# Merge gates of a decoder block: one Sigmoid on ScalarE in place of Exp, an addition and a reciprocal

**Trace summary.** How to read it: one execution, slowest core, us unless ns; L and a number is a source line. 1 busy time by engine, 2 the same in 40 slices (tenths; PEclk the granted TensorE clock), 3 DMA queues, 4 the chain that set the end, 5 groups by cost and what they waited for, 6 DMA issues and landing times. The chain is left out here.

```text
span 2390.2 us, 30486 instructions
## 1 busy us (share of the span) xinstructions
PE 2088.2 (87%) x8850; PEld 1396.6 (58%) x8850; DVE 1299.6 (54%) x2400; ACT 764.6 (32%) x1374; POOL 233.8 (10%) x637
## 2 busy tenths in 40 slices
PE   1699999989899898999999799479999999999870
PEld 0376776758686586876666444345555555555440
DVE  5533553517564175669999832435445555544435
ACT  2233442426453264541121122113332233332213
POOL 1200000102121021210000001100000000000003
PEclk9799999898878988789999899679999999999885
DMA  7110110510000000025554442338999999999906
GB/s 258 45 27 18 44 26 18 176 27 10 9 1 1 4 7 18 10 62 136 154 132 132 124 161 69 124 141 320 348 347 350 360 346 347 347 346 349 358 34 220
DMA packets 236321, 358.89 MB, mean 150 GB/s; under 512 B 27201, under 2 KB 125513, under 8 KB 236113
## 3 DMA queue, kind: packets, MB, share of 16 engines
q1 hardware_dynamic: 222802, 308.18, 38.5%
q0 software_dynamic: 7200, 26.22, 2.9%
q10 hardware_dynamic: 6240, 23.60, 2.4%
HBM read 323.33 MB, written 34.64 MB: 150 GB/s over the span
## 5 line engine op out<-in xcount | busy, mean ns | idle before, releaser
L1968 DVE TENSOR_TENSOR w_down_lo<-room,w_down_hi 128x2048 fp32r<-128x2048 f32 x68 | 152.8, 2289 | 226.4 <-ACT w_down_hi L1890 226.2
L1815 PE MATMUL GP<-wgate,xT 128*128 128x512 f32 x544 | 249.4, 612 | 17.2 <-ACT xT L1877 7.0
L1821 PE MATMUL UP<-wup,xT 128*128 128x512 f32 x544 | 239.1, 592 | 0.0
L1815 PEld LDWEIGHTS GP<-wgate,xT 128*128 128x128 f32 x544 | 103.7, 195 | 147.4 <-issue 146.4
L1821 PEld LDWEIGHTS UP<-wup,xT 128*128 128x128 f32 x544 | 100.9, 190 | 115.3 <-issue 115.3
L579 PE MATMUL nsa_O<-nsa_v,nsa_PTh 128*128 128x128 f32 x528 | 148.0, 313 | 4.9 <-DVE nsa_PTl L657 4.3
L657 DVE TENSOR_TENSOR nsa_PTl<-nsa_T,nsa_PTh 128x512 fp32r<-128x512 f32 (+4 forms) x256 | 112.5, 460 | 55.8 <-ACT nsa_PTh L622 55.1
L580 PE MATMUL nsa_O<-nsa_v,nsa_PTl 128*128 128x128 f32 x528 | 142.5, 303 | 0.0
L622 ACT ACTIVATE nsa_PTh<-nsa_T 128x512 fp32r<-128x512 f32 (+4 forms) x256 | 99.1, 413 | 115.2 <-PE nsa_T L568 113.2
L1890 ACT ACTIVATE w_down_hi<-room 128x2048 fp32r<-128x2048 f32 x68 | 126.1, 1902 | 26.9 <-issue 15.2
L611 ACT ACTIVATE nsa_X<-nsa_X,nsa_low 128x64 f32<-128x64 f32 (+4 forms) x192 | 116.2, 605 | 51.7 <-DVE nsa_low L646 50.8
(11 more groups left out here) (351 smaller groups left out, 3994.9 us busy)
## 6 DMA issues: line engine op xcount, KB each, us to landing
wgate<-in_w_exp_gate_dram SPq DMA_DIRECT2D x34, 2048.0 KB, 14.8
wup<-in_w_exp_up_dram SPq DMA_DIRECT2D x34, 2048.0 KB, 19.7
room<-in_w_exp_down_dram SPq DMA_DIRECT2D x34, 2048.0 KB, 9.9
expert_rows<-mod_ffn ACTq DMA_DIRECT2D x34, 512.0 KB, 8.6
mg_wada<-in_w_ada_dram SPq DMA_DIRECT2D x32, 512.0 KB, 3.9
mix_wq<-in_w_in_dram SPq DMA_DIRECT2D x16, 512.0 KB, 4.2
expert_rows<-room SPq DMA_DIRECT2D x16, 512.0 KB, 7.6
w_mg<-in_w_in_dram SPq DMA_DIRECT2D x16, 512.0 KB, 6.2
```

The costliest lines, as they stand in the source:

```text
L1815: last = pe.matmul(GP[s][:, :], xT[s][:, k, :], w.gate[s][:, k, :], start=(k == 0), stop=(k == ND - 1))
L1821: last = pe.matmul(UP[:, :], xT[s][:, k, :], w.up[s][:, k, :], start=(k == 0), stop=(k == ND - 1))
L1968: dve.tensor_tensor(d_lo[:, ks, :], w.down[s][:, ks, :], d_hi[:, ks, :].bitcast(F32), ALU.subtract).then_inc(d_lo_done, 1)
```

**Starting point.**

| What | Value |
|---|---|
| Median time of 3 runs (lowest to highest) | 2385.97 us (2379.05 to 2391.08) |
| Span of the profiled execution | 2390.2 us |
| TensorE matmuls busy | 2088.2 us, 87% |
| VectorE busy | 1299.6 us, 54% |
| ScalarE busy | 764.6 us, 32% |
| Merge stage in the profile | about 1053 to 1364 us from the start |
| Merge: 16 additions / 16 reciprocals on VectorE | 11.0 us / 104.9 us |
| Merge: 32 Exp on ScalarE | 18.7 us |

**Computes.**

```python
D_MODEL = 1024
SEQ = 1024
...
h = rmsnorm(x, g_pre_mix[l]) * (1 + sc_m) + sh_m
proj = h @ w_in[l]
q_a, kv_a, gl_a, qkv_b, f_b, mg = jnp.split(proj, IN_SPLITS, axis=-1)
...
y_a = nsa_attention(q_a, kcmp, vcmp, kslc, vslc, kwin, vwin, g_a, ...)
y_b = forgetting_attention(q_b, k_b, v_b, f_b + b_forget[l])
g_merge_a, g_merge_b = jnp.split(jax.nn.sigmoid(mg), 2, axis=-1)
mixed = (g_merge_a * (y_a @ w_o_nsa[l]) + g_merge_b * (y_b @ w_o_fox[l])) @ w_out[l]
x = x + gt_m * rmsnorm(mixed, g_post_mix[l])
h2 = rmsnorm(x, g_pre_ffn[l]) * (1 + sc_f) + sh_f
y = hierarchical_moe(h2.reshape(B * S, D), ...).reshape(B, S, D)
x = x + gt_f * rmsnorm(y, g_post_ffn[l])
```

**Patch.** Each gate was made as Exp of the negated product on ScalarE, and an addition of 1 and a reciprocal on VectorE, chained by a semaphore. Now ScalarE applies its Sigmoid function to the product, and VectorE goes to the two multiplications directly. The semaphore `step` is gone, and `exped` is called `gated`. Everything else is as it was.

```diff
@@ merge, ScalarE
                 act.wait_ge(mixed, n + 1)
-                act.activation(e[s][:, 0, :], bank[s][0][:, :], ACT.Exp, scale=-1.0)
-                act.activation(e[s][:, 1, :], bank[s][1][:, :], ACT.Exp, scale=-1.0).then_inc(exped, 1)
+                act.activation(e[s][:, 0, :], bank[s][0][:, :], ACT.Sigmoid)
+                act.activation(e[s][:, 1, :], bank[s][1][:, :], ACT.Sigmoid).then_inc(gated, 1)
@@ merge, VectorE
-                dve.wait_ge(exped, n + 1)
-                chain = Chain(dve, step, n * 2)
-                chain.link(dve.tensor_scalar_add(e[s][:, :, :], e[s][:, :, :], 1.0))
-                chain.link(dve.reciprocal(e[s][:, :, :], e[s][:, :, :]))
+                dve.wait_ge(gated, n + 1)
                 dve.tensor_tensor(e[s][:, 0, :], e[s][:, 0, :], bank[s][2][:, :], ALU.mult)
                 dve.tensor_tensor(e[s][:, 1, :], e[s][:, 1, :], bank[s][3][:, :], ALU.mult).then_inc(used, 1)
```

More of the change, by code:

```diff
@@ L1141, in merge @@
         weighed, cleared, b_loaded = (sem(f"mg_{n}") for n in ("weighed", "cleared", "b_loaded"))
-        multiplied, exped, step, used, mixed, h_hi_done, h_lo_done, w_hi_done, w_lo_done = (
-            sem(f"mg_{n}") for n in ("multiplied", "exped", "step", "used", "mixed", "h_hi_done",
+        multiplied, gated, used, mixed, h_hi_done, h_lo_done, w_hi_done, w_lo_done = (
+            sem(f"mg_{n}") for n in ("multiplied", "gated", "used", "mixed", "h_hi_done",
                                      "h_lo_done", "w_hi_done", "w_lo_done"))
```

**Effect.** Run time stayed within half a per cent, down by 0.43%.

The kernel with Sigmoid takes 2377.61 us (median of 8 runs, 2372.01 to 2379.90). The kernel before, run beside it, takes 2390.20 us (8 runs, 2379.05 to 2394.98). The ratio is 0.9957 with a 95% interval of 0.9937 to 0.9976, a gain of 10.3 us with an interval of 5.7 to 15.1 us (the ratios times 2390.20 us; the two medians themselves differ by 12.6 us, inside that interval). That is faster, but little beside the 116 us that VectorE no longer works.

A forecast was written before the change was run, and what follows sets the result against it. The prediction took TensorE to set the merge's pace. Terms of 10.4, 2.2 and 0.5 us sum to 13.1 us, less 0.6 us for a table load: a gain of 12.5 us, to 2373.5 us, range 2366 to 2382 us.

The forecast's parts named there:

- the forecast that had the best chance, over 0.5%: Whole kernel: faster by over 0.5%, chance 0.50, against 0.46 for within 0.5% and 0.04 for slower by over 0.5%.
- the end of the merge: Last column of the merge: without the reciprocals the last multiplications start right after the Sigmoids, about 10.4 us earlier.
- the other columns give nearly nothing: Merge columns: nearly all of some 116 us taken from VectorE lies behind TensorE's work and gives nothing.
- The change of halves: Between the merge's halves, TensorE's only wait for VectorE (4.6 us): VectorE would take up w_hi at once, about 2.2 us.
- The 0.5 us of a few longer columns: Merge: a few columns of 17.9 us go back to 17.76, about 0.5 us.
- TensorE sets the pace: Merge stage: TensorE, not the gates, sets the pace; columns start 17.76 us apart, TensorE busy 50.00 of 50 us.
- The 0.6 us taken off for a table load ahead of the last Sigmoid: End of the merge: 0.6 us off the gain for the chance that a 1.28 us table load precedes the last Sigmoid.
- The strongest way to the other side: Expert stage after the merge: a less lucky phase gives back more than the 13 us; kernel ends at 2392 us.

**Why the prediction was right, and where its sizes were off.**

The prediction was that the gain would be small, 12.5 us in all, since TensorE paces the merge, a stage of 16 columns, and hides the reciprocals. It measured 10.3 us by the ratio (5.7 to 15.1) and 14.0 us inside the merge, so the gain was seen too small there by 1.5 us. In per cent the ratio gives 0.43 (0.24 to 0.63), and the forecast that had the best chance, over 0.5%, just failed to come. The time, 2377.61 us, lay in the range; that it is 4 us above the 2373.5 us that were named goes with the kernel before, which ran 4 us slower over 8 runs than in the 3 that were known (2390.20 for 2385.97 us). That the two medians differ by 12.6 us, so close to the 12.5, is luck: the runs of the kernel before spread over 16 us.

**The main cause is the end of the merge.** The next stage starts only when the last column's gates are multiplied, and VectorE got there late: it still had the reciprocal of the column before, the weighting of the modulation matrix, and its own addition and reciprocal to do. In the kernel before, the last multiplications started 10.5 us after ScalarE's last Exp had ended, with TensorE idle for over 15 us around them. With Sigmoid they start 0.10 us after ScalarE's last result, and the last column with the way to the next stage is 22.19 us long in place of 32.78. With Sigmoid put into the last two columns alone, the merge got 10.56 us shorter of the 14.05 us that the whole change gives; with Sigmoid in the last column alone 7.38 us, since the reciprocal one column earlier still held VectorE back.

**That the other columns give nearly nothing held.** Some 116 us of VectorE's work went and the steady column stayed at 17.76 us. With Sigmoid in only three of the 16 columns the merge still got 12.93 us shorter.

**The end of the merge, forecast at 10.4 us, measured 10.6.** The forecast had VectorE done with the weighting of the modulation matrix before the last Sigmoid, so that only ScalarE remained in the way; the trace after shows VectorE waiting there for 6.18 us. The forecast left it a wait of 4.1 us, as it kept VectorE's late start in the last column (4.46 us in); without the reciprocals that start came 2.31 us in.

**The change of halves was sized at 2.2 us and measured 2.9.** This is the column in which the parts of the second half's tokens are made, too, and TensorE waits for VectorE to finish them. The cause was right: VectorE began late with the low parts of the next weights (the split), as it hung behind with the reciprocal. TensorE's wait fell from 4.65 to 2.88 us, first the kernel before and then the kernel after:

```profile
1210.81 0.80 PE L1204 MATMUL mg_ps<-mg_h_hi,mg_w_hi 128*128 128x512 f32 x1 [4.65 <-DVE mg_h_lo L1254]
```

```profile
1205.53 0.50 PE L1204 MATMUL mg_ps<-mg_h_hi,mg_w_hi 128*128 128x512 f32 x1 [2.88 <-DVE mg_h_lo L1254]
```

So the lateness gave 1.8 us and not 2.2: the start was forecast to be immediate, and VectorE starts 0.47 us after ScalarE is done; why, is open. The other 1.2 us are TensorE's clock, a term that the forecast did not have. The 48 matmuls behind the wait took 13.78 us before (1210.81 to 1224.59) and 12.62 us after (1205.53 to 1218.15). The windows show the granted clock in the two kernels, first before and then after:

```profile
1205.00:1210.00 5.00, 1.16 (x3) 0.19 (x1) 5.00 (x8) 1.45 (x3) 0.00 (x0) 0.99 1.12 293
1210.00:1212.00 2.00, 1.19 (x3) 1.00 (x4) 1.97 (x4) 0.00 (x0) 0.00 (x0) 0.50 1.19 283
1212.00:1214.00 2.00, 2.00 (x7) 1.52 (x6) 2.00 (x1) 0.00 (x0) 0.00 (x0) 0.50 0.13 30
1214.00:1216.00 2.00, 2.00 (x6) 1.61 (x5) 2.00 (x1) 0.00 (x0) 0.00 (x0) 0.50 0.00 0
1216.00:1218.00 2.00, 2.00 (x9) 1.55 (x8) 1.97 (x2) 0.00 (x0) 0.00 (x0) 0.82 0.00 0
```

```profile
1204.00:1206.00 2.00, 0.47 (x2) 0.43 (x3) 2.00 (x5) 0.00 (x0) 0.00 (x0) 1.00 0.00 0
1206.00:1208.00 2.00, 2.00 (x8) 1.57 (x7) 1.97 (x4) 0.00 (x0) 1.14 (x1) 0.67 0.03 8
1208.00:1210.00 2.00, 2.00 (x6) 1.52 (x6) 1.82 (x6) 0.00 (x0) 0.14 (x1) 0.50 0.00 0
1210.00:1212.00 2.00, 2.00 (x10) 1.68 (x9) 1.69 (x6) 0.00 (x0) 0.00 (x0) 0.97 0.04 10
```

The number behind the last bracket is the clock, as a share of full speed. After the wait of 4.65 us it was at half (1.2 GHz) from TensorE's first matmul on and for some 6 us. After the wait of 2.88 us TensorE's first matmuls still ran at full clock (2.4 GHz), and half clock lasted some 3 us. In the Trainium skill the page "TensorE: Matmul & The Clock Gate", section "What's actually happening", tells of a gate on TensorE's clock with these two levels; the rows agree, with 0.50 and 1.00 and between them only in windows that hold a change.

**The 0.5 us of a few longer columns came as forecast, but "TensorE sets the pace" was not the whole reason.** VectorE's column took 18.17 us with the reciprocal in it and TensorE's 17.76, so VectorE fell behind by 0.41 us a column and made TensorE wait only once the 2 us or so of leeway were used up: in the second half of the kernel before it began the weights' split 2.33 us into the first column and 4.43 us into the sixth, the first that was longer (17.94 us). With Sigmoid in three columns alone the change of halves ended sooner, VectorE had less leeway from there on, and two columns took 18.18 and 18.14 us. The 48.23 of 50 us for which VectorE was busy looked like room that was not there, as the time between VectorE's chained instructions isn't counted as busy.

**The 0.6 us taken off for a table load ahead of the last Sigmoid should not have been taken off.** Six table loads came with Sigmoid, all in the first half, and none near the end. The first of them moved ScalarE's next instruction by about 1.3 us: that instruction starts 1.56 us after the column's first matmul (1072.87 less 1071.31), and 0.29 us in the kernel before (1074.76 less 1074.47). In the Trainium skill the page "ScalarE: Activation LUTs", section "What ACT_TABLE_LOAD costs", puts a switch at 1283 ns for the load and 2.66 us with the drain of the engine. The load's row agrees; the drain doesn't show here, where the engine had sat idle for 15 us before it.

The strongest way to the other side that the prediction named, that the expert stage falls into a less lucky phase and gives the gain back, did not happen here: from the transfer of `w_out` to the end it is 1026.1 us before and 1026.2 us after. It isn't a fixed number, though. In the profile of the run with Sigmoid in the first 14 columns it is 1032.3 us (2388.7 less 1356.38), 6 us more behind the same code, and this kernel, over 10 runs, was still 0.34% faster than the kernel before. What makes it differ was not looked into.

**What to carry to other kernels.**

When two engines are both near full in a stage, work taken from one of them pays where the stage drains or turns over, not in its middle. Read the last column on its own and ask what each engine still has queued there: here two columns of 16 held three quarters of the merge's gain, and the backlog from the column before counted for 3.1 us of it. And measure an engine's period from start to start and not by its busy share: VectorE's 48.23 of 50 us stood for a period that was longer than TensorE's.

**What the runs showed of the hardware that was not expected.**

- Sigmoid and Exp cost the same on a tile of 128x512: 583 to 588 and 579 to 588 ns. The reciprocal of a tile of 128x1024 on VectorE took 6.55 us, 9.5 times the addition's 0.69 us.
- Where the loop has Copy and Sigmoid in turn, a table was loaded ahead of Copy and again ahead of Sigmoid, in three iterations of the first half's loop; in the second half's loop, with the same code, there was none.
- A wait of TensorE that was 1.77 us shorter (2.88 for 4.65 us) gave another 1.16 us in the 48 matmuls behind it, since the half clock lasted for less of them. It doesn't go on in proportion: with Sigmoid in three columns alone the wait was 2.50 us, and the same 48 matmuls took 12.65 us, for 12.62 behind the wait of 2.88 us. At the end of the merge the same did not pay: TensorE's idle time fell from 15.32 to 4.94 us, but half clock was granted in the matmuls behind it in both kernels, and the next stage waits there for its transfer of `w_out` (1.73 and 1.53 us).
